# Second-layer attention rebuilt: normalised scores with keys on partitions, outputs of a head summed in PSUM

## The diff under test

`attention`, the preparation block and the two norms are replaced by one block, `turned_attention`, with all 16 heads unrolled. Each head has its scores made twice, both from float32r operands whose products are stacked over 128 partitions (high half and low half of the queries against the keys; in the second product the rest of the keys, the positions and the forget sums). First with queries on partitions: VectorE adds the mask, negates and takes the minimum in one operation, ScalarE sums the exponentials. From them come minus the maximum plus the logarithm of gate over sum, which is split, transposed and placed as rows of the second operand. Then with keys on partitions: the products carry these rows, so the exponential that ScalarE takes is the gated, normalised probability and is already in the layout that the product with the values needs. The values are the left operand (64 columns), and the units of a head add up in one PSUM bank. The small weights are loaded during the projection; the compression works on 16 positions of stacked halves instead of 32. The norms become squares on ScalarE, sums on TensorE, a gain on the columns, and a row scale that is applied when the output projection, whose two halves now go to banks of their own, is added to the residual.

The core of the diff (bodies of the new block shortened to the order and the operations of one head):

```diff
+    def pe_block_apart(self, pe, pair, b, operands):
+
+        for h in range(2):
+            pe.wait_ge(self.split_ready, 4 * pair + 2 * b + h + 1)
+            for j in range(4):
+                if h == 0:
+                    pe.wait_ge(self.drained[j], 2 * pair + b)
+                for k in range(4 * h, 4 * h + 4):
+                    for n, (wp, xp) in enumerate(((0, 0), (0, 1), (1, 0))):
+                        lhsT, rhs = operands((self.high, self.low)[wp][:, h, k % 4, :], xp, j, k)
+                        mm = pe.matmul(self.bank[4 * h + j][:, :], lhsT, rhs, start=k % 4 == 0 and n == 0,
+                                       stop=k % 4 == 3 and n == 2)
+                if h == 1:
+                    mm.then_inc(self.product, 1)
+            if h == 0:
+                mm.then_inc(self.half_used, 1)
...
-        attention(nc, "nsa", sem, bank, ident, q_from(0, 1), [selected, compressed, window], 2, O, 0, slope)
-        attention(nc, "fox", sem, bank, ident, q_from(2, 2), [fox], 4, O, 4 * P, None,
...
+        turned_attention(nc, A, bank, ident, vecT, T4, R2, slab, w1, w2, pe_rows, wf, bf, w_loaded, pe_loaded, f_loaded,
+                         hT, ring, gemm, tb, mix_scale)
...
-            norm_to_cols(nc, name, sem, sb, bank, ident, O, VAT[name + "_2"], vecT, hT, at=at, width=4 * P, width_at=at * P)
...
+    def scaled_residual(eng, p, b):
+
+        for j in range(4):
+            cols = x[:, j, b * 512:(b + 1) * 512]
+            eng.wait_ge(gemm.product, 4 * (2 * gemm.done + b) + j + 1)
+            eng.scalar_tensor_tensor(cols, bank[j][:, :], mix_scale[:, j:j + 1], cols, ALU.mult, ALU.add).then_inc(half_added, 1)
+            eng.wait_ge(half_added, 4 * b + j + 1)
+            eng.scalar_tensor_tensor(cols, bank[4 + j][:, :], mix_scale[:, 4 + j:5 + j], cols, ALU.mult, ALU.add)\
+               .then_inc(gemm.drained[j], 1)
+    half_added = sem("half_added")
+    gemm.phase(1, block_pieces(ring, A["w_out_2"][0]), lambda p: rows_of(hT), None, scaled_residual, unrolled=True, apart=True)
...
+            def second_queries(H):
+
+                b = H % 3
+                if H >= 3:
+                    pool.wait_ge(s["s_done"], s_end(H - 3, len(units_of(H - 3)) - 1))
+                if H < NSA:
+                    pool.wait_ge(s["positions"], 2)
+                    pool.tensor_scalar(Q2[0:64, b, :], slope_rows, 2.0 ** (-8.0 * (H + 1) / HEADS), None, ALU.mult)\
+                        .then_inc(s["sloped"], 1)
+                else:
+                    if H < NSA + 3:
+                        link(pool.memset(Q2[0:32, b, :].bitcast(F32), 1.0))
+                    pool.memset(Q2[32:64, b, :].bitcast(F32), 0.0).then_inc(s["sloped"], 1)
+                pool.wait_ge(s["sloped"], H + 1)
+                pool.wait_ge(s["q_high"], H + 1)
+                pool.tensor_copy(Q2[64:128, b, :], QS[H % 2 * HD:(H % 2 + 1) * HD, b, :]).then_inc(s["q_copied"], 1)
+                pool.wait_ge(s["q_copied"], H + 1)
...
+            def queries_by_keys(H, pos):
+                if pos == 0:
+                    pe.wait_ge(s["q_copied"], H + 1)
+                    pe.wait_ge(s["q_low"], H + 1)
+                    pe.wait_ge(s["sloped"], H + 1)
+                b, (high, rest) = H % 3, head_keys(H, pos)
+                if H >= NSA:
+                    pe.wait_ge(s["fox_keys_twice"], H - NSA + 1)
+                    pe.wait_ge(s["fox_keys_rest"], 2 * (H - NSA) + 2)
+                    pe.wait_ge(s["f_moved"], 32)
+                at = a_before(H) + 4 * pos
+                for q in range(TT):
+                    n = at + q if pos != CMP or H >= NSA else at
+                    if n >= 2:
+                        pe.wait_ge(s["maxed"], n - 1)
+                    rows = slice(q * P, (q + 1) * P)
+                    if pos == CMP and H < NSA:
+                        out, keys = AB(n)[:, 32 * q:32 * q + 32], slice(0, 32)
+                    else:
+                        out, keys = AB(n)[:, 0:nk[q]], slice(0, nk[q])
+                    pe.matmul(out, QS[:, b, rows], high[:, keys], start=True, stop=False)
+                    mm = pe.matmul(out, Q2[:, b, rows], rest[:, keys], start=False, stop=True)
+                    if pos != CMP or H >= NSA or q == TT - 1:
+                        mm.then_inc(s["a_done"], 1)
...
+            def turn(H):
+                n = 2 * len(units_of(H))
+                pe.wait_ge(s["added_split"], H + 1)
+                for q in range(TT):
+                    mm = pe.transpose(TB[0:n, q * P:(q + 1) * P], nm[:, H % 2, q, 0:n].bitcast(F32), ident[:, :])
+                mm.then_inc(s["turned"], 1)
+
+            def keys_by_queries(H, pos):
+                b, (high, rest) = H % 3, head_keys(H, pos)
+                if pos == 0:
+                    pe.wait_ge(s["moved"], H + 1)
+                n = s_before(H, pos)
+
+                def free(n):
+                    if n < 7 * NSA:
+                        if n >= 3:
+                            pe.wait_ge(s["exp_done"], n - 2)
+                    else:
+                        pe.wait_ge(s["exp_done"], max(n - 1, 7 * NSA))
+
+                def tile(kt, out, last):
+                    keys, queries = slice(kt * P, (kt + 1) * P), slice(kt * P, SEQ)
+                    pe.matmul(out, high[:, keys], QS[:, b, queries], start=True, stop=False)
+                    pe.matmul(out, rest[:, keys], Q2[:, b, queries], start=False, stop=False)
+                    mm = pe.matmul(out[:, 0:P], identR[:, :], maskT[:, :], start=False, stop=True)
+                    if last:
+                        mm.then_inc(s["s_done"], 1)
+                free(n)
+                if pos == CMP and H < NSA:
+                    out = SB(n)[0:NCMP, :]
+                    pe.matmul(out, high[:, 0:NCMP], QS[:, b, :], start=True, stop=False)
+                    pe.matmul(out, rest[:, 0:NCMP], Q2[:, b, :], start=False, stop=False)
+                    pe.matmul(out, identR[0:NCMP, 0:NCMP], cmaskT, start=False, stop=True).then_inc(s["s_done"], 1)
+                    return
+                tile(0, SB(n)[:, :], True)
+                free(n + 1)
+                tile(1, SB(n + 1)[:, 0:384], False)
+                tile(3, SB(n + 1)[:, 384:512], True)
+                free(n + 2)
+                tile(2, SB(n + 2)[:, 0:256], True)
...
+            def values(H, pos, part=None):
+                U = unit(H, pos)
+                out, probs = OB[H % 2][0:HD, :], PT[U % 3]
+                if part != 1:
+                    if pos == 0 and H >= 2:
+                        pe.wait_ge(s["stored"], H - 1)
+                    pe.wait_ge(s["exp_done"], s_end(H, pos))
+                if pos == CMP and H < NSA:
+                    pe.matmul(out, vC[:, H // 4, :], probs[0:NCMP, 0:SEQ], start=False, stop=True).then_inc(s["pv_done"], 1)
+                    return
+                if H < NSA:
+                    v = lambda kt: R2[:, 1, kt, (2 * pos + H // 4) * HD:(2 * pos + H // 4 + 1) * HD]
+                else:
+                    v = lambda kt: R2[:, 0, kt, (H - NSA) * HD:(H - NSA + 1) * HD]
+                if part != 1:
+                    pe.matmul(out, v(0), probs[:, 0:512], start=pos == 0, stop=False)
+                    pe.matmul(out[:, P:], v(1), probs[:, 512:896], start=False, stop=False)
+                if part != 0:
+                    pe.matmul(out[:, 2 * P:], v(2), probs[:, 1024:1280], start=False, stop=False)
+                    pe.matmul(out[:, 3 * P:], v(3), probs[:, 896:1024], start=False, stop=H >= NSA).then_inc(s["pv_done"], 1)
...
+            for H in range(NSA):
+                keys_by_queries(H, SEL)
+                if H + 1 < NSA:
+                    queries_by_keys(H + 1, WIN)
+                keys_by_queries(H, WIN)
+                values(H, SEL)
+                if H + 1 < NSA:
+                    queries_by_keys(H + 1, CMP)
+                else:
+                    turn(H + 1)
+                keys_by_queries(H, CMP)
+                values(H, WIN)
+                if H + 2 == NSA:
+                    pe.wait_ge(s["fox_ones"], 1)
+                queries_by_keys(H + 2, 0)
+                if H + 1 < NSA:
+                    turn(H + 1)
+                values(H, CMP)
+            for H in range(NSA, ALL):
+                keys_by_queries(H, 0)
+                if H + 2 < ALL:
+                    queries_by_keys(H + 2, 0)
+                if H > NSA:
+                    values(H - 1, 0)
+                if H + 1 < ALL:
+                    turn(H + 1)
+                if H > NSA:
+                    sum_squares(H - NSA - 1)
+            values(ALL - 1, 0)
+            sum_squares(7)
...
+            def sums(H, pos):
+                if pos == CMP and H < NSA:
+                    act.wait_ge(s["cmp_ready"], H + 1)
+                    act.activation(cj[:, :, :], cj[:, :, :], ACT.Exp).then_inc(s["cmp_exp"], 1)
+                    return
+                at, r = a_before(H) + 4 * pos, row_of(H, pos)
```

(162 more changed lines are left out.)

571 lines of the change are left out of this document (410 added, 161 removed).

## What the kernel has to compute

```python
def masked_softmax(logits, mask):
    logits = jnp.where(mask, logits.astype(jnp.float32), NEG)
    m = jnp.max(logits, axis=-1, keepdims=True)
    e = jnp.exp(logits - m) * mask
    return e / jnp.maximum(jnp.sum(e, axis=-1, keepdims=True), 1e-30)
...
        # nsa: three branches of one head, each with the slope sl of the head
        lc = lc - sl * dist_c                       # 31 compressed keys
        p_c = masked_softmax(lc, mask_c); o_c = p_c @ v_c
        p_s = masked_softmax(ls - sl * dist_s, mask_s); o_s = p_s @ vs
        p_w = masked_softmax(lw - sl * dist_w, mask_w); o_w = p_w @ vw
        o = gb[..., 0:1] * o_c + gb[..., 1:2] * o_s + gb[..., 2:3] * o_w
...
        # fox: c is the running sum of log_sigmoid(f_logit)
        l = q @ k * scale + (cb[..., None] - c[:, :, None, :])
        o = masked_softmax(l, causal) @ v
...
        mix = jnp.concatenate([rmsnorm_2(o_nsa, gn_nsa[i]), rmsnorm_2(o_fox, gn_fox[i])], axis=-1)
        h = h + mix @ w_out[i]
```

## Baseline

| What | us |
| --- | --- |
| median of 3 runs (3412.87 to 3426.59) | 3425.31 |
| the profiled execution | 3399.26 |
| its span | 3397.7 |
| TensorE busy | 2961.2 (87%) |
| VectorE busy | 1941.8 (57%) |
| ScalarE busy | 1620.0 (48%) |
| mean granted TensorE clock | 0.87 |

### Its profile

How to read it: one execution, slowest core, us unless ns; L and a number is a source line. 1 busy time by engine, 2 the same in 40 slices (tenths; PEclk the granted TensorE clock), 3 DMA queues, 4 the chain that set the end, 5 groups by cost and what they waited for, 6 DMA issues and landing times. The chain is left out here.

```text
span 3397.7 us, 38945 instructions
## 1 busy us (share of the span) xinstructions
PE 2961.2 (87%) x12711; PEld 2370.0 (70%) x12711; DVE 1941.8 (57%) x2162; ACT 1620.0 (48%) x1820; POOL 138.4 (4%) x206
## 2 busy tenths in 40 slices
PE   6849687888899989699996569999999999999947
PEld 4538454677688868577875458888888888888835
DVE  2442344333333322333333359999999999999953
ACT  3332233221332322133343158888888888888722
POOL 0020000000000000000000200000000000000010
PEclk9979667999899989655578579999999999999968
DMA  4143000222222222300010179999999999999950
GB/s 158 62 182 143 15 0 0 74 75 77 72 99 99 99 75 64 52 1 0 0 50 1 42 281 387 375 382 387 371 389 377 380 389 374 384 387 373 376 202 25
DMA packets 172352, 618.20 MB, mean 182 GB/s; under 512 B 16950, under 2 KB 42184, under 8 KB 136304
## 3 DMA queue, kind: packets, MB, share of 16 engines
q1 hardware_dynamic: 152328, 554.20, 43.0%
q0 software_dynamic: 14768, 44.15, 3.4%
q10 hardware_dynamic: 5184, 18.88, 1.4%
HBM read 575.70 MB, written 41.45 MB: 182 GB/s over the span
## 5 line engine op out<-in xcount | busy, mean ns | idle before, releaser
L1433 PE MATMUL bank<-unit_high,hT_high 128*128 128x512 f32 x1680 | 667.1, 397 | 6.6 <-DVE hT_low L1529 4.6
L1517 DVE TENSOR_TENSOR unit_low<-weight_ring,unit_high 128x2048 fp32r<-128x2048 f32 x280 | 636.5, 2284 | 54.3 <-ACT unit_high L1591 51.3
L1435 PE MATMUL bank<-unit_high,hT_low 128*128 128x512 f32 x1680 | 657.1, 391 | 0.0
L1434 PE MATMUL bank<-unit_low,hT_high 128*128 128x512 f32 x1680 | 656.9, 391 | 0.0
L1591 ACT ACTIVATE unit_high<-weight_ring 128x2048 fp32r<-128x2048 f32 x280 | 536.7, 1918 | 192.1 <-PE bank L1435 170.8
L178 DVE TENSOR_TENSOR split_low<-weight_ring,split_high 128x2048 fp32r<-128x2048 f32 (+1 forms) x92 | 208.1, 2270 | 649.3 <-ACT split_high L175 649.3
L175 ACT ACTIVATE split_high<-weight_ring 128x2048 fp32r<-128x2048 f32 (+1 forms) x92 | 173.6, 1897 | 684.6 <-PE bank L158 653.3
L1433 PEld LDWEIGHTS bank<-unit_high,hT_high 128*128 128x128 f32 x1680 | 317.0, 189 | 83.5 <-issue 17.2
L1435 PEld LDWEIGHTS bank<-unit_high,hT_low 128*128 128x128 f32 x1680 | 316.8, 189 | 66.9
L1434 PEld LDWEIGHTS bank<-unit_low,hT_high 128*128 128x128 f32 x1680 | 317.4, 189 | 62.7
L1517 DVE TENSOR_TENSOR unit_low<-raw_units,unit_high 128x2048 fp32r<-128x2048 f32 x140 | 317.2, 2286 | 6.0 <-ACT unit_high L1591 5.9
(11 more groups left out here) (400 smaller groups left out, 4160.9 us busy)
## 6 DMA issues: line engine op xcount, KB each, us to landing
weight_ring<-in_w_up SPq DMA_DIRECT2D x226, 1024.0 KB, 6.7
weight_ring<-in_w_down SPq DMA_DIRECT2D x86, 1024.0 KB, 8.7
raw_units<-in_w_up SPq DMA_DIRECT2D x70, 1024.0 KB, 8.7
raw_units<-in_w_down SPq DMA_DIRECT2D x70, 1024.0 KB, 6.3
weight_ring<-in_w_in SPq DMA_DIRECT2D x36, 1024.0 KB, 7.4
expert_out<-expert_rows ACTq DMA_DIRECT2D x36, 512.0 KB, 7.6
expert_out<-blank_rows POOLq DMA_DIRECT2D x31, 512.0 KB, 21.3
weight_ring<-in_w_out SPq DMA_DIRECT2D x8, 1024.0 KB, 7.5
```

The lines of the kernel that those rows point to most:

```text
L1433: pe.matmul(bk, h[:, k, :], wh, start=first, stop=False)
L1434: pe.matmul(bk, h[:, k, :], wl, start=False, stop=False)
L1435: return pe.matmul(bk, l[:, k, :], wh, start=False, stop=last)
L1517: dve.tensor_tensor(ul[:, u % SPLIT, :], raw[raw_at(i, u)], uh[:, u % SPLIT, :].bitcast(F32), ALU.subtract)\
```

## On the chip

The edit saved 1.4% of the run time.

The changed kernel takes 3369.39 us (median of 4 runs, 3364.89 to 3380.4) against 3420.89 us before (median of 4). The ratio is 0.9856, with a 95% interval of 0.982 to 0.9891: about 50 us faster, where 159 had been forecast. The profiled execution took 3373.59 us, its span is 3372.0 us.

A forecast was written before the change was run, and what follows sets the result against it. TensorE was taken to set the pace around the change. Nsa heads -117, fox heads -3, preparation -19, norms -22 and output projection +2 gave about -159 us: 3266 us, between 3205 and 3330.

The forecast's parts named there:

- direction: Whole kernel: faster by over 0.5%, chance 0.94; within 0.5%, 0.03; slower, 0.03.
- The expected reasons: Nsa heads: transposes and narrow value products go, and wide, dense products bring TensorE's clock up from 0.50.
- The terms at the edges: Preparation with the filling of the first head 52 us, from 71 (-19); norms a tail of 8 us, from 30 (-22).
- One reading: Nsa heads before: 40 transposes needed by a pair of branches, which the change removes.
- The nsa term: Nsa heads: 19 us a head, 152 us in all, from 269 us; -117 us in the sum.
- 14 to 15 at full clock: TensorE in one new nsa head: 28 us at clock 0.5, 14 to 15 at full clock, against 33.6 before.
- waits between the engines: Nsa heads: some waits, given no size of their own, included in the 19 us a head.
- The table loads: ScalarE in an nsa head: if logarithm and exponential need different tables, two 1.28 us loads raise 11.5 us to 14.
- The fox term: Fox heads: as many scores twice, fewer steps behind them; 66 us, from 69; -3 us in the sum.
- The output projection: Output projection: eight more VectorE additions make it 49 us, from 47; +2 us in the sum.

## Review

### Why the prediction was right in direction and wrong in size

**What was right.** TensorE set the pace of the nsa heads before (busy 260 of 269 us at a granted clock of 0.50), and the new products made them faster: 269 us became 195. The expected reasons were a little less work and a higher clock, and both came. Busy time times clock, an estimate of TensorE's work at full clock, went from 130 to 116 us, where the forecast had 14 to 15 us a head; the clock rose from 0.50 to 0.72. The larger part of the gain is the clock: at 0.50 the new products would take about 231 us. The terms at the edges came out: 52 us were forecast for the preparation with the filling of the first head and 54 measured, 8 us for the norms and 9 measured. The forecast was 3266 us, in a range of 3205 to 3330; measured were 3369. One reading was wrong and entered no term: the transposes of the probabilities were taken as 40 for a pair of branches, where the trace before has 160 of the full ones in eight heads, 20 for a pair of branches.

**The nsa term was mis-sized: 19 us a head forecast, 24 measured (195 us in place of 152), and the step that failed is "14 to 15 at full clock".** The 19 us were 14 to 15 us of TensorE at full clock and 4 to 5 us for waits between the engines. The waits came as sized: TensorE stood idle for 34 us of the nsa stretch, 4.3 us a head. But it was busy for 20 us a head and not 14 to 15, because it was granted 0.72 of full speed. What was not seen is that the waits themselves cost the clock. After each of the ten pauses of 2.7 to 3.4 us TensorE ran at 1.2 GHz before it came back to 2.4. With the logarithm replaced by a copy, so that ScalarE loads no tables, the three nsa heads that hold nothing else had no pause above 0.8 us: the granted clock was 1.00, the same products took TensorE 14.7 us a head and a head took 16 us, where in the changed kernel a head of these three took 24 us, 20.7 of them busy. So of 24 us, 6 are the lower clock and 3 are idle time. Why the clock stays up through the shorter pauses was not taken apart.

**Where the pauses come from.** Each engine works through its own program in order, and a head's logarithms are a round trip between two of them: VectorE, ScalarE (load, logarithm, load, exponential), VectorE. VectorE stood still in it with the maxima of a later head behind, the score banks were full, and TensorE paused for about 3 us a head in the nsa part and 4 in the fox part, 46 us together. With the maxima moved ahead of the wait the kernel took 3331 us, 38 less; with the table loads gone and the old order, 3308 us, 62 less. With the maxima first, no loads, and the new small tile widened to 256 bytes, it took 3280 us: with the maxima first VectorE is 2.0 us late for TensorE's transposes in each of seven heads, with or without the loads, so the two gains do not add. Three further pauses, 9 us in the changed kernel, stand behind the running sum of the forget gates, about 6 us of VectorE's time placed ahead of the maxima in three nsa heads. They stayed in every kernel with the new attention, and no run moved them.

**The table loads.** They were seen as a possibility, priced rightly at two of 1.28 us a head (32 loads of 1283 ns came, one ahead of each logarithm and one ahead of each exponential after it) and then added to ScalarE's busy time, where they stayed below TensorE's. What counts is where they stand: between two waits of other engines. The Trainium skill, page ScalarE: Activation LUTs, section "What ACT_TABLE_LOAD costs", states about 1283 ns for the load, and the trace agrees with a mean of 1283 ns; the section "Table sets: the hidden batching unit" states that one set holds both functions, so that a logarithm and an exponential need a single load. In this kernel, where the loads are placed automatically, each head had two; the measurement decides.

**The fox term was wrong in sign: 66 us forecast, 102 measured, 69 before.** The step that failed here is that the forecast took the fox heads as so much work, with no wait in the term. TensorE's work is as before (64 us busy at a clock of 0.82, then 72 at 0.75), but its idle time rose from 5 to 30 us. A fox head has one unit of scores where an nsa head has three, so the same round trip of the logarithms has fewer products to hide behind. Taking the maxima first brought the stretch of the fox products from 92 to 63 us, at a clock of 0.90 instead of 0.74.

**The output projection took 57 us, 49 forecast.** Halves in banks of their own make the second 512 columns wait until VectorE has drained the first, in eight additions instead of four: TensorE waits 5.9 us for `x_rows`, ahead of a stretch that is granted 0.70. No run took this alone.

**A cost outside the changed code, 22 to 31 us, was not in the sum at all.** The change keeps a new tile of 128 bytes a partition in place to the end. In the output projection, the experts and the last stage, whose moving operands are placed behind it, every 512-column float32r product then takes about 0.2325 us instead of 0.2266; over the experts that is 1304 us instead of 1274. The kernel before with nothing but an unused tile of that size took 3448 us, 31 more; the changed kernel with the tile at 256 bytes took 3347 us, 22 less. This is shown for the tile's size. What in the place of the operands makes the difference is not. In all slow products of these traces one operand lies ahead of the tile and one behind it, and a pad ahead of both was not tried. Nor is every such product slow: in the changed kernel's second-layer projection the tile lies between the operands together with other small tiles, and the period is 0.2266 us.

**The account.** Against the 159 us forecast: 43 are missing in the nsa heads, 36 in the fox heads, 11 in the three other stages, 30 in the experts. That makes 120 and leaves 39 of the forecast; the runs measured about 50. What runs ahead of the attention alone moves a profiled execution by some 20 us from one to the next: the forget gates' product starts at 1387 us before and at 1385 to 1408 us in the six kernels with the new attention, and the clock granted from 400 to 600 us, in the first layer that nothing here changes, lies between 0.59 and 0.71. So the account is no closer than that.

The main cause of the measured outcome: in the nsa heads TensorE's work fell by about a tenth and its clock rose from 0.50 to 0.72, which took 74 us off them. It did not rise further, and the fox heads lost 33 us, because each head's logarithms stand in line between VectorE and ScalarE while TensorE pauses (38 us come back by reordering alone). And a 128-byte tile gives 22 to 31 us back in the experts.

What stays open: why the place of the operands changes the period, what the forget gates' sum would give if it stood elsewhere, and what the separate banks of the output projection cost, since no run took these alone.

### What to carry to other kernels

When a kernel is rebuilt from independent units into a chain across engines, sum the busy times last: for each wait, ask what stands behind it in that engine's program and which engine needs it. A round trip of small instructions belongs behind work that another engine waits for, but not so far behind that it is late itself, and a pause of TensorE costs its own length and the slow products after it (here 3 us and 6 us a head). After any change that adds a lasting on-chip tile, compare the period of an untouched, saturated loop before and after; here it told of 30 us in a stage that the diff does not touch.

### What the runs showed of the hardware

- A 512-column float32r product, back to back at a granted clock of 1.00, has a period of 0.2266 us, or of about 0.2325 us in the experts and the last stage when an unrelated tile of 128 bytes is put between the places of its two operands; with 256 bytes the period is 0.2267 us. Both orders showed it: stationary operand behind the tile (second-layer projection of the padded kernel before, 0.2332 us) and moving operand behind it (output projection of the changed kernel, 0.2335 us).
- The same 220 or so products of three nsa heads took 72 us at a granted clock of 0.71 with pauses of 3.1 to 3.4 us once in a head, 61 and 63 us at 0.84 and 0.78 with pauses of 2.0 us, and 48 us at 1.00 with pauses of 0.6 to 0.8 us. In the changed kernel, behind a pause of 3.2 us that ended at 1529.5 us, the period of a 512-column product was 0.43 us up to 1531.6, and 0.23 us at 1537.6.
- Exponential and logarithm in turn cost two table loads of 1.28 us each time, although the logarithm worked on 12 columns in 0.21 us.
